# Layer 1 heads: next head's transfers by group on two queues, and the turn of half a head moved ahead of the value products

## What was changed

Three things differ. `K` of the next head is loaded by groups of key chunks, each as soon as the last step's scores of that group are done, with a semaphore for each group. `M_row` of the next head goes to ScalarE's queue, right after the last decay of a head, and SyncE no longer waits for that decay before it sends `Q`. And TensorE's turn of half a head stands between the scores of step n + 1 and the value products of step n, and no longer behind the latter.

```diff
--- before.py
+++ after.py
@@ -2564,20 +2564,26 @@
         ga, gM, gm = (carve(sx, "p a b -> p (a b)", i) for i in range(3))
         unit, graw = (carve(W, "p a b c -> p (a b c)", i) for i in range(2))
         sems = ("zero rows_in rows_in2 bias_in x_ok l_ok rows_ok gturned cols_ok m_st pcol_in floor_ok gstep gact_step "
-                "row_in k_in q_in q_last_in v_in skip_in v_hi v_lo w_hi w_lo scored weighted d_ok diag_ok av_ps av_sb mean_ok root normed "
+                "row_in k_in0 k_in1 k_in2 q_in q_last_in v_in skip_in v_hi v_lo w_hi w_lo scored weighted d_ok diag_ok av_ps av_sb mean_ok root normed "
                 "turned skip_ok y_half y_ok step stored")
         with phase(nc, sems) as (block, s):
             def gate_rows_in(eng, a, sem):
                 for g in range(GROUPS4):
                     eng.dma_start(graw[32 * a:32 * a + 4, g * LRT:(g + 1) * LRT], B.gates[32 * g + 4 * a:32 * g + 4 * a + 4, :]).then_inc(sem, 16)
 
+            k_in = [s[f"k_in{g}"] for g in range(3)]
+
+            def rows_in(eng, h):
+                eng.dma_start(Mrow[:].rearrange("p d t -> p (d t)"),
+                              B.M_d[h:h + 1].rearrange("o d t -> o (d t)").broadcast_to([P, 2 * SEQ])).then_inc(s["row_in"], 16)
+
             @block.sync
             def _(sp):
                 last = (TQ - 1) * P
 
-                def load_k(h):
-                    for kt in range(4):
-                        sp.dma_start(K[:, kt], B.k_d[h * 4 + kt]).then_inc(s["k_in"], 16)
+                def load_k(h, g):
+                    t = slice(groups[g][0] * CH, sum(groups[g]) * CH)
+                    sp.dma_start(K[:, :, t], B.k_d[h * 4:h * 4 + 4, :, t].rearrange("k p t -> p k t")).then_inc(k_in[g], 16)
 
                 def load_q(h):
                     sp.dma_start(Q[:, :, 0:last], B.q_d[h * 4:h * 4 + 4, :, 0:last].rearrange("k p t -> p k t")).then_inc(s["q_in"], 16)
@@ -2588,10 +2594,6 @@
                 def load_v(h):
                     for kt in range(4):
                         sp.dma_start(vraw[:, kt], B.v_d[h * 4 + kt]).then_inc(s["v_in"], 16)
-
-                def load_rows(h):
-                    sp.dma_start(Mrow[:].rearrange("p d t -> p (d t)"),
-                                 B.M_d[h:h + 1].rearrange("o d t -> o (d t)").broadcast_to([P, 2 * SEQ])).then_inc(s["row_in"], 16)
 
                 def load_sz(h):
                     sp.dma_start(sz[:], B.sz_d[h * 4:h * 4 + 4].rearrange("k p t -> p k t")).then_inc(s["skip_in"], 16)
@@ -2607,7 +2609,8 @@
                 for a in (2, 3):
                     gate_rows_in(sp, a, s["rows_in2"])
                 load_q(0)
-                load_k(0)
+                for g in range(3):
+                    load_k(0, g)
                 load_q_last(0)
                 load_v(0)
                 sp.dma_start(pcol[:], A.cols1_d.rearrange("k p j -> p k j")).then_inc(s["pcol_in"], 16)
@@ -2616,7 +2619,7 @@
                 for d in range(2):
                     sp.dma_start(B.M_d[:, d], gM[64 * d:64 * d + 4, CTX:]).then_inc(s["m_st"], 16)
                 sp.wait_ge(s["m_st"], 32)
-                load_rows(0)
+                rows_in(sp, 0)
                 for h in range(HEADS1):
                     if h + 1 < HEADS1:
                         sp.wait_ge(s["v_lo"], 4 * (h + 1))
@@ -2625,13 +2628,12 @@
                         store(h - 1)
                         load_sz(h)
                     if h + 1 < HEADS1:
-                        sp.wait_ge(s["d_ok"], TQ * (h + 1))
-                        load_rows(h + 1)
                         sp.wait_ge(s["scored"], 3 * (TQ * h + TQ - 1))
                         load_q(h + 1)
                         sp.wait_ge(s["skip_ok"], 4 * (h + 1))
-                        sp.wait_ge(s["scored"], 3 * TQ * (h + 1))
-                        load_k(h + 1)
+                        for g in range(3):
+                            sp.wait_ge(s["scored"], 3 * (TQ * h + TQ - 1) + g + 1)
+                            load_k(h + 1, g)
                         load_q_last(h + 1)
                 store(HEADS1 - 1)
                 sp.wait_ge(s["stored"], 64 * HEADS1)
@@ -2651,11 +2653,12 @@
                     i = n % TQ
                     if i == 0:
                         pe.wait_ge(s["q_in"], 16 * (n // TQ + 1))
-                        pe.wait_ge(s["k_in"], 64 * (n // TQ + 1))
                     if i == TQ - 1:
                         pe.wait_ge(s["q_last_in"], 16 * (n // TQ + 1))
                     for g, (j0, m) in enumerate(groups):
                         x = 3 * n + g
+                        if i == 0:
+                            pe.wait_ge(k_in[g], 16 * (n // TQ + 1))
                         if x >= 4:
                             pe.wait_ge(s["weighted"], x - 3)
                         if turns:
@@ -2701,13 +2704,13 @@
                     h, i = n // TQ, n % TQ
                     if n + 1 < STEPS:
                         scores(n + 1, turns)
-                    values(n)
                     if i == 5:
                         turn(h, 0, n + 2)
                         turns += 1
                     if i == 1 and h:
                         turn(h - 1, 1, n + 2)
                         turns += 1
+                    values(n)
                 turn(HEADS1 - 1, 1, STEPS)
 
             @block.scalar
@@ -2732,6 +2735,9 @@
                             arg = dg[:, n % 2, d] if j == c else Mrow[:, d, i * P:(i + 1) * P]
                             last = act.activation(W[:, n % 2, slot(d, c, j)], arg, ACT.Exp, bias=cols[:, d, j, h, 0:1])
                     last.then_inc(s["d_ok"], 1)
+                    if i == TQ - 1 and h + 1 < HEADS1:
+                        act.wait_ge(s["d_ok"], n + 1)
+                        rows_in(act, h + 1)
 
                 def high(n):
                     act.wait_ge(s["weighted"], 3 * n + 3)
@@ -2846,7 +2852,8 @@
                     else:
                         dve.wait_ge(s["m_st"], 32)
                         dve.wait_ge(s["pcol_in"], 16)
-                    dve.wait_ge(s["k_in"], 64 * (h + 1))
+                    for g in range(3):
+                        dve.wait_ge(k_in[g], 16 * (h + 1))
                     for kt in range(4):
                         dve.tensor_scalar(sx[:, kt], K[:, kt, CTX:], pcol[:, 4 * h + kt, 11:12], None, ALU.mult).then_inc(s["skip_ok"], 1)
```

## What the kernel has to compute

```python
s = jnp.einsum('bhtd,bhsd->bhts', qc, kc) * dmat
num = jnp.einsum('bhts,bhsv->bhtv', s, vc) + g_inter[..., None] * jnp.einsum('bhvk,bhtk->bhtv', c0, qc)
den = jnp.sum(s, -1) + g_inter * jnp.einsum('bhk,bhtk->bht', n0, qc)
h = num / jnp.maximum(jnp.abs(den), jnp.exp(-m_t))[..., None]
...
y = from_heads(head_norm(h, LN_EPS, True)) * norm_g + skip * xc
return (y * jax.nn.silu(z.astype(jnp.float32))).astype(z.dtype)
```

## The kernel as it stood

| | |
|---|---|
| median of 3 runs (lowest to highest) | 3214.56 us (3212.66 to 3219.08) |
| the profiled execution, its own time | 3219.44 us |
| its span in the profile | 3217.6 us |
| TensorE matmul busy (PE) | 2601.8 us, 81% |
| weight load (PEld) | 2223.6 us, 69% |
| VectorE (DVE) | 1672.8 us, 52% |
| ScalarE (ACT) | 913.0 us, 28% |
| GpSimd (POOL) | 847.3 us, 26% |
| mean granted TensorE clock | 0.891 |

### Profiler output for the unedited kernel

How to read it: one execution, slowest core, us unless ns; L and a number is a source line. 1 busy time by engine, 2 the same in 40 slices (tenths; PEclk the granted TensorE clock), 3 DMA queues, 4 the chain that set the end, 5 groups by cost and what they waited for, 6 DMA issues and landing times. The chain is left out here.

```text
span 3217.6 us, 47592 instructions
## 1 busy us (share of the span) xinstructions
PE 2601.8 (81%) x19846; PEld 2223.6 (69%) x19846; DVE 1672.8 (52%) x2456; ACT 913.0 (28%) x1438; POOL 847.3 (26%) x779
## 2 busy tenths in 40 slices
PE   4899999955888863555685999999599989999787
PEld 2577677744777752544564877777498989999665
DVE  2136886542455524788457464646544545454333
ACT  1114333311222223454212323232233323232211
POOL 1211111135565622445223111111021211111322
PEclk9899999977889875677797999999799999999898
DMA  6613554533333312010352232322411212110531
GB/s 252 212 51 92 159 161 132 159 124 90 73 98 106 92 41 74 17 41 25 129 104 81 93 116 99 114 100 100 168 44 73 86 73 86 73 53 1 203 98 59
DMA packets 286068, 318.04 MB, mean 99 GB/s; under 512 B 109727, under 2 KB 233062, under 8 KB 283166
## 3 DMA queue, kind: packets, MB, share of 16 engines
q1 hardware_dynamic: 285216, 314.77, 30.6%
q10 hardware_dynamic: 638, 0.23, 0.0%
HBM read 202.30 MB, written 112.56 MB: 98 GB/s over the span
## 5 line engine op out<-in xcount | busy, mean ns | idle before, releaser
L2665 PE MATMUL PS<-Q,K 128*128 128x128 f32 x2560 | 304.1, 282 | 59.0 <-DMA K<-k_d 27.7
L2665 PEld LDWEIGHTS PS<-Q,K 128*128 128x128 f32 x2560 | 300.4, 199 | 62.2 <-issue 55.9
L2783 POOL TENSOR_TENSOR weights_lo<-weights,weights_hi 128x1664 fp32r<-128x1664 f32 x32 | 121.3, 3790 | 597.3 <-ACT weights_hi L2741 597.3
L2692 PE MATMUL PS<-V_hi,weights_hi 128*128 128x258 f32 x832 | 239.3, 288 | 5.3 <-DVE H L2891 2.7
L376 PE MATMUL PS<-hT_hi,w_in_hi 128*128 128x512 f32 (+1 forms) x640 | 239.7, 374 | 0.0
L377 PE MATMUL PS<-hT_lo,w_in_hi 128*128 128x512 f32 (+1 forms) x640 | 236.5, 370 | 0.0
L2693 PE MATMUL PS<-V_lo,weights_hi 128*128 128x258 f32 x832 | 236.4, 284 | 0.0
L378 PE MATMUL PS<-hT_hi,w_in_lo 128*128 128x512 f32 (+1 forms) x640 | 236.2, 369 | 0.0
L2694 PE MATMUL PS<-V_hi,weights_lo 128*128 128x258 f32 x832 | 235.5, 283 | 0.0
L376 PE MATMUL PS<-h_hi,w_in_hi 128*128 128x512 f32 (+1 forms) x624 | 229.4, 368 | 5.1 <-PEq L109 5.1
L2169 PE MATMUL PS<-w_out_hi,y_in_hi 128*128 128x512 f32 x416 | 168.6, 405 | 71.3 <-DVE y_in_lo L2107 39.3
(11 more groups left out here) (378 smaller groups left out, 5959.9 us busy)
## 6 DMA issues: line engine op xcount, KB each, us to landing
chunk_in<-in_d SPq DMA_DIRECT2D x40, 512.0 KB, 3.4
w_in<-in_e_w_in_dram SPq DMA_DIRECT2D x30, 512.0 KB, 5.0
xnew<-in_o_w_in_dram SPq DMA_DIRECT2D x30, 512.0 KB, 6.0
in_d<-xnat SPq DMA_DIRECT2D x20, 640.0 KB, 6.1
modw<-in_mod_w_dram SPq DMA_DIRECT2D x8, 1536.0 KB, 19.0
xnat<-in_mod_w_dram SPq DMA_DIRECT2D x8, 1536.0 KB, 7.7
v_d<-xnew SPq DMA_DIRECT2D x16, 640.0 KB, 2.9
k_d<-xc SPq DMA_DIRECT2D x16, 640.0 KB, 2.9
```

Source lines behind the costliest of these rows:

```text
L2665: last = pe.matmul(PS[:, 4 + x % 4, (j - j0) * P:(j - j0 + 1) * P], K[:, kt, j * P:(j + 1) * P], Q[:, kt, i * P:(i + 1) * P], start=(kt == ...
L2692: pe.matmul(out, wh, VH[:, j, q], start=(j == seen[0]), stop=False)
```

## Expected

The prediction took TensorE to set the pace where the change acts. From 3214.6 us, less 23.7 (head-change waits) and 7 (dips), plus 48 (turn waits) and 16 (new dips), it summed to 3248 us and took 3246 us, range 3232 to 3256.

## Measured

Slower: a run takes 0.98% more time than it did.

The changed kernel takes 3247.67 us (median of 4 runs, 3244.01 to 3257.45) against 3216.82 us of the kernel before in the same rounds: 31 us more, ratio 1.0098 with a 95% interval of 1.0069 to 1.0128. It is slower, by 1%. Of both kernels the profile shows one execution: spans 3217.6 and 3242.2 us, mean granted clock 0.891 in both over the whole span. The heads' steps can be set off from the rest: from the end of TensorE's wait for the weighing in the scores of step 1 to the first value product of the last step.

A forecast was written before the change was run, and what follows sets the result against it.

The forecast's parts named there:

- TensorE sets the pace, what it waits for is lost: In the heads' steps TensorE's 80 score and 78 value matmuls, 18.3 us, run without a gap, so its waits are lost.
- The turn will wait 7.2 us, from the end of the scores to the end of the normalisation: At the turn before the value products, TensorE stands 7.2 us for the normalised half head; seven times 6.9 is 48 us lost.
- The three gaps at head changes go, 23.7 us: At head changes, three TensorE waits for K vanish because Q and K's first megabyte leave earlier; all 23.7 us gained.
- K's first piece leave about 5.5 us earlier: At a head change, K's first megabyte leaves about 5.5 us earlier; every group should land before step 6's values end.
- Each gap drops the clock; three dips go (7 us), seven come (16 us): After TensorE's stalls the granted clock falls, 2.3 us lost each: three old dips go, 7 us; seven new come, 16 us.
- The strongest way to the other side: In delayed steps VectorE and ScalarE run ahead, the half is ready when scores end: about 3184 us; faster by over 0.2%: 0.04.
- Its estimate without the dips behind the new waits: For the whole kernel, if no clock dips follow the new stalls at the turns: 3232 us.

## Review

### Why the prediction was right

It gave 3246 us with a range of 3232 to 3256 us; measured were 3247.67 us, 31 us above the 3216.82 us of the kernel before.

**The main cause** of the slowdown is the new place of the turn, the 16 transposes of a normalised half head. It stands ahead of the value products, right behind the scores, where the half head isn't normalised yet: TensorE waited 7.0 us for VectorE in each of seven steps, 49.0 us, and the clock dips that followed cost 17.4 us more. With the turn alone moved, the kernel took 3273.67 us, 57.7 us more than before. With the turn put back and only the transfers changed it took 3188.83 us, 27.2 us less. The sum of the two, 30.5 us, agrees with what the whole change did (30.9 us).

**"TensorE sets the pace, what it waits for is lost."** Held. With the turn moved alone, the trace has seven waits of 49.0 us in all, less 2.0 us of small waits that went, and 14.7 us lost to the clock behind them; the three gaps at head changes and their dips were 2.8 us shorter. That makes 58.9 us. The stretch of the trace from step 1 to step 31 of the heads grew by 57.4 us in the same execution, and the kernel's time by 57.7 us.

**"The turn will wait 7.2 us, from the end of the scores to the end of the normalisation."** Held, at 7.0 us seven times out of seven. VectorE first weighs the new scores, then normalises (5.36 us for four tiles). Before the change the 9.45 us of value products covered what of this was left when the scores ended. That it is this wait, and not the place as such, was shown by turning one step later, still ahead of the value products: the kernel took 3204.09 us, 44 us less than the changed one, and what was left was seven waits of 2.5 us for the weighing, and in the trace a dip of the clock behind three of them.

**"The three gaps at head changes go, 23.7 us."** Held; none was left in the trace. The working had K's first piece leave about 5.5 us earlier, and there it was too small. Counted from the end of the value products behind which the next head's scores stand, it left 14.5 us ahead, where K had left 7.4 us ahead before, so 7.1 us earlier; the last piece landed 1.4 us before the next head's scores began. With K loaded in one piece, and only Q and M_row sent another way, three gaps of 7.7 us in all were left.

**"Each gap drops the clock; three dips go (7 us), seven come (16 us)."** Held. In the 8 us behind the three old gaps the granted clock was 0.67 to 0.77 (6.8 us lost), behind the seven new waits 0.62 to 0.78 (17.4 us lost). With the waits filled by 30 matmuls of constants, which nothing reads, the clock stayed at 1.00 and the kernel took 3233.83 us, 14 us less than the changed one, though the turns began as late; all four of its executions were below all four of the changed kernel. The Trainium skill, in "TensorE: Matmul & The Clock Gate", Part 1, says that the slow level is the default state and that activity releases the throttle. The trace agrees: 1.00 through the filled wait, 0.76 on average in the unfilled one of the same step, and 0.50 in the first 2 us behind it.

**The strongest way to the other side**, that VectorE and ScalarE would run ahead so that the half is ready in time, didn't come about. The weighing of the same scores stands before the normalisation on VectorE in all seven steps, so both are late together whatever the delay of TensorE.

**What the sum leaves open.** Its terms by the traces come to 34 us, the stretch from step 1 to step 31 of the heads grew by 31.5 us (618.64 to 650.13 us), and the medians lie 31 us apart. The runs of the changed kernel spread over 13 us, so that the forecast came within 2 us of the median is in part luck; that its terms were right is not (23.7, 7, 48 and 16 us forecast, 23.7, 6.8, 47 and 17.4 us read). Its estimate without the dips behind the new waits was 3232 us; the kernel with the filled waits took 3233.83 us.

### What to carry to other kernels

Before an operation is moved ahead on the engine that sets the pace, look up when its last input is ready: an operation with one late input, put in front of work whose inputs are there, turns covered time into a wait, and here 7.0 us of it in each of seven steps. Put it where its input has been ready for a while, and where the buffers that it writes are free. When a change has two parts, run each alone: here 27 us of gain lay hidden under 58 us of loss. In a chain of transfers that share a queue, ask first which of them can leave earlier. The Trainium skill, in "Perfetto Trace Analysis", section "DMA Optimizations", says that splitting transfers may let some start sooner; here K by groups closed the last 7.7 us of gaps, and sending what had stood before K in the queue earlier or another way was the larger part (16 of 23.7 us).

### What the runs showed of the hardware

- Short waits can also drop the clock. Gaps of 2.07, 3.25 and 2.37 us (K in one piece) were each followed by a granted clock of 0.79 in 8 us; of the seven waits of 2.51 us (the turn one step later) three were followed by 0.79 to 0.81, and four by 1.00. The same wait costs 2.5 us or 4.2 us. The fall can come after the work has begun again: in the first of the seven the clock was 1.00 through the wait, 0.91 in the first us behind it and 0.50 in the second.
- Matmuls of an identity matrix with itself, whose result nothing reads, kept the clock at 1.00 through the filled waits and in the 8 us behind all seven.
- A float32 matmul call of 128 columns is two instructions on TensorE, about 112 ns apart; 60 calls took 13.4 us. A transpose call is one: 16 calls, 1.91 us.
- Transposes take longer at the slow clock too: 3.62 us at a granted clock of 0.50, in place of 1.91 us, for the 16 of a turn.
